# Gathers of u and v rows in runs of three in a transformer kernel with a product-key expert layer

## The chip, the cores and the metric

The kernel runs on one core of one Trainium2 chip. The metric is the device time of one execution in microseconds (us). The engines are PE (TensorE), DVE (VectorE), ACT (ScalarE), POOL (GpSimd) and SP (SyncE), each with its own queue of instructions that it works off in order. They meet through semaphores. 16 DMA engines move data between device memory and SBUF.

## What is computed

256 tokens of width 1024 go through two blocks, all in float32. The change touches the first block only: two layers, each a mixer (differential attention, short convolution, gated linear attention) followed by `peer`, an expert layer. Cut to what matters here:

```
def peer(xn, w_q, keys1, keys2, u, v):
    ...
    v1, i1 = lax.top_k(s1, PEER_TOPK)
    v2, i2 = lax.top_k(s2, PEER_TOPK)
    ...
    experts = (e1 * PEER_NKEYS + e2).reshape(T, hk)        # 8 heads x 16 picks a token
    gates = jax.nn.softmax(sc, axis=-1).reshape(T, hk)
    def block(args):                                       # 128 tokens
        xb, eb, gb = args
        ub = jnp.take(u, eb, axis=0)
        hb = jax.nn.gelu(jnp.einsum('tkd,td->tk', ub, xb), approximate=False)
        vb = jnp.take(v, eb, axis=0)
        return jnp.einsum('tk,tkd->td', gb * hb, vb)
```

For each token 128 rows of `u` and 128 rows of `v`, 1024 floats each, are picked out of tables of 16384 rows. The second block (feed-forward, dilated attention, retention) follows and is the same in both kernels.

## The kernel before

The first block is worked in four stages (`STAGES`: two layers by two tiles of 128 tokens). A stage has 128 picks (`PICKS`: 8 heads of 16), so there are 512 picks n in all. For one pick, one row of `u` and one of `v` is fetched for each of the 128 tokens: an indirect DMA of 512 KB, with a token on each partition.

- POOL issues the gathers. `gather_u(n)` (L2221) writes slot n mod 6 of the ring `urow` (`RING` is 6), after a wait until the dot product of pick n - 6 is done (`u_used`). At the first pick of a head it also waits for the head's expert numbers (`eid_ready`). `gather_v(n)` (L2230) does the same on the ring `vrow` with `v_used`. v lags u by `LAG_V` = 18 picks, since the weight of a pick is known only when its head's dots are done.
- DVE runs `dot(n)` (L1522): the row of u times the token's activations `xn`, summed. Between dots it works pieces of `route` (L1470 to L1517), which finds the next head's expert numbers after picks 6 to 10 of a head; L1517 is its last instruction. After a head's last dot, `weight` (L1535) forms the weights.
- ACT turns a weight into a diagonal matrix (`diagonal`, L2008), at a lag of 19. PE multiplies it with the v row and sums in PSUM (`weighted_row`, L835, four matmuls a row), at a lag of 21, and then gives the slot back (`v_used`).
- The mixer of the next stage is strewn between the picks. `Strewn` runs a piece of it when the loop reaches the slot `BASE[i] + at[name]`. Each engine has its own table: `DVE_AT`, `ACT_AT`, `PE_AT`, `POOL_AT`. `BASE` is -6, 128 and 256 for stages 1, 2 and 3; stage 0's mixer lies ahead of the picks. POOL's own pieces are short: `sum`, `sum2` and `stats` take the inverse square root of a norm (L2163) for which DVE waits at `normed` (L1220), `normed2` (L1220) and `stats2` (L1434); `diff0`, `diff1` (L2202) mask a tile for ACT; `inter` is a root too.
- SP streams the weights of the stages (`half`, 1 MB each) through its own DMA queue.

POOL's loop sets the order of all this on its queue: at step n it issues gather u(n), then gather v(n - 18), then the pieces due at slot n. All gathers leave through one queue of POOL and are counted as queue q0 of the profile.

Of the kernel before, what the change touches and what calls it, by code (L numbers as in the profile page):

```python
# [47 lines left out]
NKEY = 128  # L48
TOPK = 16
RING = 6  # L50
DIAGS = 8


# [110 lines left out]
STAGES = DEPTH * NT  # L164
PICKS = PH * TOPK
LAG_V, LAG_DIAG, LAG_SUM = 18, 19, 21
# [44 lines left out]
def program(nc, a, out, scratch, plan):  # L211
    ctx = ExitStack()
    with ctx:
# [3 lines left out]
        def sem(name):  # L217
            return ctx.enter_context(nc.semaphore(name))
# [17 lines left out]
        def part(*shape, at=None):  # L236
            if at is not None:
                pos[0] = at
            n = math.prod(shape)
            v = arena[:, pos[0]:pos[0] + n]  # L240
            pos[0] += n
            assert pos[0] <= ARENA, pos
            if len(shape) == 1:
                return v
            names = "abcde"[:len(shape)]
            return v.rearrange(f"p ({' '.join(names)}) -> p {' '.join(names)}", **dict(zip(names, shape)))
# [21 lines left out]

        urow = part(RING, D)
        vrow = part(RING, D)  # L270
        score = part(PH, 2, NKEY)
# [45 lines left out]
        h1 = hflat[:, 0:KD * P].rearrange("p (k s) -> p k s", k=KD)  # L317
        diag = hflat[:, KD * P:KD * P + DIAGS * P].rearrange("p (d q) -> p d q", d=DIAGS)
        mid = junk[:, P:2 * P].rearrange("p (a c i) -> p a c i", a=2, c=2)
# [57 lines left out]
        own_dve, own_act, own_pool = sem("own_dve"), sem("own_act"), sem("own_pool")  # L377
        u_ready = [sem(f"u_row_ready_{r}") for r in range(RING)]
        v_ready = [sem(f"v_row_ready_{r}") for r in range(RING)]
        u_used, v_used, diag_ready = sem("u_rows_used"), sem("v_rows_used"), sem("diagonals_ready")  # L380
# [59 lines left out]
        def _(pe):  # L440
# [385 lines left out]
            def weighted_row(n):  # L826
# [5 lines left out]
                pe.wait_ge(diag_ready, n + 1)  # L832
                pe.wait_ge(v_ready[n % RING], 16 * (n // RING + 1))
                for half in range(2):
                    ins = nc.tensor.matmul(pb[:, 2 * t + half, :], diag[:, n % DIAGS, :],  # L835
                                           vrow[:, n % RING, half * CH:(half + 1) * CH],
                                           start=n % PICKS == 0, stop=(n + 1) % PICKS == 0)
# [939 lines left out]
        def _(act):  # L1777
# [225 lines left out]
            def diagonal(n):  # L2003
                u, k = divmod(n, TOPK)
                act.wait_ge(wgt_ready, u + 1)
                if n >= DIAGS:
                    act.wait_ge(v_used, n - DIAGS + 1)
                A.activation(diag[:, n % DIAGS, :], ident, ACT.Copy, scale=wgt[:, u % 4, k:k + 1]).then_inc(diag_ready, 1)  # L2008

# [139 lines left out]
        def _(pool):  # L2149
# [65 lines left out]
            def gather_u(n):  # L2215
                u, k = divmod(n, TOPK)
                if k == 0:
                    pool.wait_ge(eid_ready, u + 1)
                if n >= RING:
                    pool.wait_ge(u_used, n - RING + 1)  # L2220
                G.indirect_dma_start(  # L2221
                    out=urow[:, n % RING, :], out_offset=None, in_=table_u,
                    in_offset=bass.IndirectOffsetOnAxis(ap=eid[:, u % 4, k:k + 1], axis=0)
                ).then_inc(u_ready[n % RING], 16)

            def gather_v(n):
                u, k = divmod(n, TOPK)
                if n >= RING:
                    pool.wait_ge(v_used, n - RING + 1)
                G.indirect_dma_start(  # L2230
                    out=vrow[:, n % RING, :], out_offset=None, in_=table_v,
                    in_offset=bass.IndirectOffsetOnAxis(ap=eid[:, u % 4, k:k + 1], axis=0)
                ).then_inc(v_ready[n % RING], 16)

            def first_block():
                mixers = Strewn(stage, POOL_AT)
                mixers.upto(-1)
                for n in range(STAGES * PICKS):
                    gather_u(n)
                    if n >= LAG_V:  # L2240
                        gather_v(n - LAG_V)
                    mixers.upto(n)
                for n in range(STAGES * PICKS - LAG_V, STAGES * PICKS):
                    gather_v(n)
# [41 lines left out]
            load_gains()  # L2286
            pool.wait_ge(tab_ready, 16)
            first_block()
            for name, L in plan:
                if name == "final":  # L2290
# [165 lines left out]
```

## Time and profile before

| | us |
|---|---|
| median of 3 runs | 3456.35 |
| lowest and highest | 3454.53, 3457.43 |
| the profiled execution | 3452.77 |
| its span, first to last instruction | 3450.9 |
| granted TensorE clock, mean | 0.964 |

| engine | busy us | share of the span |
|---|---|---|
| PE | 3068.3 | 89% |
| DVE | 1333.5 | 39% |
| POOL | 1230.5 | 36% |
| ACT | 569.8 | 17% |

The gathers of u start at 151.5 us and those of v end at 1713.8 us after the start of the span; that is where the change acts. The second block fills the rest. The page cuts the span into 40 slices of 86.3 us, so the gathers fill slices 2 to 20. Busy shares of the whole span mix the two blocks and say little on the first; the tables by windows are the ones to read.

### The profile page before, as it was taken

The page shows a single profiled execution, that of the slowest core. Times are in us where ns is not written, and L with a number is a line of the kernel's source. Part 1 is how long each engine was busy: PE and PEld are TensorE (multiplying, and loading weights), DVE is VectorE, ACT ScalarE, POOL GpSimd, SP SyncE. Part 2 cuts the span into 40 slices and gives each one's busy share as a digit, 9 for nine tenths or more (in the row PEclk, how much of TensorE's full clock was granted, in tenths as well). Part 3 has the DMA queues.
Part 4 walks back from the last instruction along what each step waited for, and adds up shares of the span by engine and source line. Part 5 has one row for each costly group of instructions (what it writes and reads, how often), then busy time and mean ns, then how long its engine had stood idle before and what let it go on. Part 6 is the DMA issues. An engine that isn't in the chain of part 4 may idle for free.

```text
span 3450.9 us, 29921 instructions
## 1 busy us (share of the span) xinstructions
PE 3068.3 (89%) x10668; PEld 1771.5 (51%) x10668; DVE 1333.5 (39%) x3257; ACT 569.8 (17%) x1359; POOL 1230.5 (36%) x1119
## 2 busy tenths in 40 slices
PE   7669887898889989777889999998999999986999
PEld 4334333343334434222377677775776767443676
DVE  3377755766566765666210122231001012023100
ACT  2122212222122222111100011110000001021000
POOL 1177776877678776777600000000000002000000
PEclk9889999999999999999999999999999999998999
DMA  6699999999999999999844455534444434422442
GB/s 210 220 355 401 406 404 405 388 390 406 404 407 392 405 406 403 407 397 379 335 152 146 131 136 138 138 97 161 156 146 142 161 126 159 146 97 73 163 159 97
DMA packets 436757, 883.75 MB, mean 256 GB/s; under 512 B 54475, under 2 KB 219115, under 8 KB 436508
## 3 DMA queue, kind: packets, MB, share of 16 engines
q0 software_dynamic: 150688, 549.37, 40.7%
q1 hardware_dynamic: 282864, 332.52, 29.7%
q8 instruction: 69, 1.13, 0.1%
q10 hardware_dynamic: 3084, 0.31, 0.1%
q14 instruction: 52, 0.43, 0.0%
HBM read 880.95 MB, written 1.16 MB: 256 GB/s over the span
## 4 chain that ended last, share of the span: by engine, by line
PE 57%; POOL 14%; DMA 14%; DVE 7%; issue 5%; ACT 2%; POOLq 0%; DVEq 0%; ACTq 0%; SPq 0%
PE pb L858 18%; DMA arena<-in_peer_v,arena 8%; PE pb L873 7%; POOL arena L2221 7%; PE pb L835 7%; POOL arena L2230 6%; PE pb L472 6%; DMA arena<-in_peer_u,arena 5%; PE pb L928 5%; PE pb L582 4%; PE pb L940 2%; PE pb L491 2%; PE pb L516 1%; DVE arena L1522 1%; PE pb L973 1%
## 5 line engine op out<-in xcount | busy, mean ns | idle before, releaser
L835 PE MATMUL pb<-arena,hT 128*128 128x512 f32 x2048 | 988.9, 616 | 202.6 <-DMA arena<-in_peer_v,arena 168.4
L1522 DVE CUSTOM_DVE_ANT_0 arena<-arena,xn 128x1024 f32<-128x1024 f32 x512 | 629.1, 1235 | 473.2 <-DMA arena<-in_peer_u,arena 472.7
L835 PEld LDWEIGHTS pb<-arena,hT 128*128 128x128 f32 x2048 | 372.0, 193 | 750.4 <-issue 657.4
L2221 POOL DMA_INDIRECT arena<-in_peer_u,arena x512 | 573.1, 1119 | 222.7 <-issue 147.4
L2230 POOL DMA_INDIRECT arena<-in_peer_v,arena x512 | 557.8, 1089 | 203.6 <-issue 120.9
L858 PE MATMUL pb<-hT,arena 128*128 128x256 f32 x2816 | 623.2, 383 | 3.3 <-ACT hT L1794 3.3
L858 PEld LDWEIGHTS pb<-hT,arena 128*128 128x128 f32 x2816 | 540.8, 192 | 95.2 <-issue 17.2
L2163 POOL TENSOR_TENSOR st<-st,mhalf 128x1 f32<-128x1 f32 (+2 forms) x44 | 34.3, 780 | 1540.4 <-DVE st L1147 1368.9
L582 PE MATMUL pb<-arena,hT 128*128 128x512 f32 x768 | 357.7, 610 | 14.0 <-ACT arena L1836 7.3
L1570 DVE TENSOR_TENSOR arena<-arena,pb 128x256 f32<-128x256 f32 x88 | 37.1, 421 | 831.3 <-ACT arena L2036 831.3
L873 PE MATMUL pb<-arena 128*128 128x512 f32 x576 | 253.1, 592 | 0.0
L582 PEld LDWEIGHTS pb<-arena,hT 128*128 128x128 f32 x768 | 147.4, 196 | 196.3 <-issue 175.0
L2008 ACT ACTIVATE hT<-tab,arena 128x128 f32<-128x128 f32 x512 | 171.0, 389 | 171.2 <-DVE arena L1535 129.0
L472 PE MATMUL pb<-arena,hT 128*128 128x512 f32 x448 | 192.7, 592 | 0.8 <-ACT arena L1794 0.8
L873 PEld LDWEIGHTS pb<-arena 128*128 128x128 f32 x576 | 109.4, 190 | 122.4 <-issue 120.5
L928 PE MATMUL pb<-hT,arena 128*128 128x256 f32 x768 | 171.7, 384 | 0.0
L2036 ACT ACTIVATE arena<-pb 128x256 f32<-128x256 f32 x88 | 33.8, 385 | 830.9 <-PE pb L858 830.9
L928 PEld LDWEIGHTS pb<-hT,arena 128*128 128x128 f32 x768 | 147.2, 193 | 21.3 <-issue 1.3
L1836 ACT ACTIVATE arena<-pb 128x512 f32<-128x512 f32 (+3 forms) x164 | 79.3, 483 | 416.5 <-PE pb L928 125.0
L472 PEld LDWEIGHTS pb<-arena,hT 128*128 128x128 f32 x448 | 85.0, 190 | 107.3 <-issue 106.2
L940 PE MATMUL pb<-arena,hT 128*128 128x384 f32 x256 | 85.0, 486 | 0.0
L940 PEld LDWEIGHTS pb<-arena,hT 128*128 128x128 f32 x256 | 47.5, 190 | 30.0
(287 smaller groups left out, 1981.1 us busy)
## 6 DMA issues: line engine op xcount, KB each, us to landing
arena<-in_w_in SPq DMA_DIRECT2D x48, 1024.0 KB, 11.7
arena<-in_ffn_w_gate SPq DMA_DIRECT2D x44, 1024.0 KB, 7.2
arena<-in_ffn_w_up SPq DMA_DIRECT2D x44, 1024.0 KB, 9.7
arena<-in_ffn_w_down SPq DMA_DIRECT2D x44, 1024.0 KB, 5.0
arena<-in_attn_w_in SPq DMA_DIRECT2D x72, 512.0 KB, 7.2
arena<-in_peer_w_q SPq DMA_DIRECT2D x32, 1024.0 KB, 11.7
arena<-in_ret_w_in SPq DMA_DIRECT2D x16, 2048.0 KB, 8.4
arena<-in_w_out SPq DMA_DIRECT2D x16, 1024.0 KB, 11.7
```

The source lines that it names most:

```text
L472: ins = nc.tensor.matmul(o, src[:, k, t * P:(t + 1) * P], wk[:, k, :], start=first and k == 0, stop=last and k == KD - 1)
L582: ins = nc.tensor.matmul(o, h1[:, part * (KD // 2) + k, :], wk[:, k, :], start=part == first and k == 0, stop=part != first and k == KD // ...
L835: ins = nc.tensor.matmul(pb[:, 2 * t + half, :], diag[:, n % DIAGS, :], vrow[:, n % RING, half * CH:(half + 1) * CH], start=n % PICKS == 0 ...
L858: ins = nc.tensor.matmul(o[:, g * SEQ:(g + 1) * SEQ], wk[:, g, k, m * P:(m + 1) * P], hT[:, k, :], start=k == 0, stop=k == KD - 1)
L873: ins = nc.tensor.matmul(pb[:, 2 * t + half, :], ffh[:, s, m, t * P:(t + 1) * P], wd[:, s, m, half * CH:(half + 1) * CH], start=j == 0 and ...
L928: ins = nc.tensor.matmul(o, wk[:, m, k, :], hT[:, k, :], start=k == 0, stop=k == KD - 1)
L940: ins = nc.tensor.matmul(o, hT[:, k, t * P:(t + 1) * P], wv[:, :, k, :], start=k == 0, stop=k == KD - 1)
L1522: V.tensor_tensor_reduce(out=row, in0=row, in1=xn[:, n // PICKS % NT, :], scale=1.0, scalar=0.0, op0=ALU.mult, op1=ALU.add, accum_out=hdot ...
L1836: A.activation(dst, src(bank()), ACT.Copy).then_inc(took[0], 1)
L2008: A.activation(diag[:, n % DIAGS, :], ident, ACT.Copy, scale=wgt[:, u % 4, k:k + 1]).then_inc(diag_ready, 1)
L2221: G.indirect_dma_start(out=urow[:, n % RING, :], out_offset=None, in_=table_u, in_offset=bass.IndirectOffsetOnAxis(ap=eid[:, u % 4, k:k + ...
L2230: G.indirect_dma_start(out=vrow[:, n % RING, :], out_offset=None, in_=table_v, in_offset=bass.IndirectOffsetOnAxis(ap=eid[:, u % 4, k:k + ...
```

## The change

The loop of POOL's `first_block` acts on every third step only. At n = 0, 3, 6, ... it issues the gathers of u for picks n, n + 1, n + 2, and then those of v for picks n - 18, n - 17, n - 16. The last run has two of each (picks 510 and 511). The pieces of the mixer still come at their own step n, after whatever gathers have been issued; nothing else is moved, and the waits in `gather_u` and `gather_v` are as they were. Ring sizes, lags and tables stay.

```
+RUN = RING // 2
...
                 for n in range(STAGES * PICKS):
-                    gather_u(n)
-                    if n >= LAG_V:
-                        gather_v(n - LAG_V)
+                    if n % RUN == 0:
+                        picks = range(n, min(n + RUN, STAGES * PICKS))
+                        for m in picks:
+                            gather_u(m)
+                        for m in picks:
+                            if m >= LAG_V:
+                                gather_v(m - LAG_V)
                     mixers.upto(n)
```

On POOL, where the first gathers of v stand (`st` is the tile of norms, `grow` that of gains; the table `in_peer_u` or `in_peer_v` tells a gather of u from one of v), before:

```order
L2221 DMA arena<-in_peer_u,arena 128x1024 x19
L2230 DMA arena<-in_peer_v,arena 128x1024
L2221 DMA arena<-in_peer_u,arena 128x1024
L2230 DMA arena<-in_peer_v,arena 128x1024
L2221 DMA arena<-in_peer_u,arena 128x1024
L2230 DMA arena<-in_peer_v,arena 128x1024
L2163 TENSOR_TENSOR st<-st,mhalf 128x1
```

and now (lines are one higher, and rows that follow one another are counted):

```order
L2222 DMA arena<-in_peer_u,arena 128x1024 x21
L2231 DMA arena<-in_peer_v,arena 128x1024 x3
L2164 TENSOR_TENSOR st<-st,mhalf 128x1
```

The first gather of v stands behind two more gathers of u; the root of stage 1's `sum` (slot 20) stands behind the same 24 gathers as before.

On POOL around the root of stage 3's `sum` (slot 282), before:

```order
L2221 DMA arena<-in_peer_u,arena 128x1024
L2230 DMA arena<-in_peer_v,arena 128x1024
L2163 TENSOR_TENSOR st<-st,mhalf 128x1
L2160 DMA grow<-in_norm_ffn 128x1024
L2221 DMA arena<-in_peer_u,arena 128x1024
L2230 DMA arena<-in_peer_v,arena 128x1024
L2221 DMA arena<-in_peer_u,arena 128x1024
L2230 DMA arena<-in_peer_v,arena 128x1024
```

and now:

```order
L2222 DMA arena<-in_peer_u,arena 128x1024 x3
L2231 DMA arena<-in_peer_v,arena 128x1024 x3
L2164 TENSOR_TENSOR st<-st,mhalf 128x1
L2161 DMA grow<-in_norm_ffn 128x1024
L2222 DMA arena<-in_peer_u,arena 128x1024 x3
L2231 DMA arena<-in_peer_v,arena 128x1024 x3
```

Since 282 is a multiple of three, the root now stands behind the gathers of steps 283 and 284 as well, four more than before.

## Rows read from the trace of the kernel before

**Rows 1.** The page's second part: gigabytes per second in 40 slices.

```profile
GB/s 210 220 355 401 406 404 405 388 390 406 404 407 392 405 406 403 407 397 379 335 152 146 131 136 138 138 97 161 156 146 142 161 126 159 146 97 73 163 159 97
```

**Rows 2.** The page's fifth part: groups; busy, mean ns | idle before, releaser.

```profile
L1522 DVE CUSTOM_DVE_ANT_0 arena<-arena,xn 128x1024 f32<-128x1024 f32 x512 | 629.1, 1235 | 473.2 <-DMA arena<-in_peer_u,arena 472.7
...
L2221 POOL DMA_INDIRECT arena<-in_peer_u,arena x512 | 573.1, 1119 | 222.7 <-issue 147.4
L2230 POOL DMA_INDIRECT arena<-in_peer_v,arena x512 | 557.8, 1089 | 203.6 <-issue 120.9
```

**Rows 3.** Windows: us; busy PE, PEld, DVE, ACT, POOL (count); clock, DMA share, GB/s.

```profile
480.00:640.00 160.00, 134.57 (x351) 57.82 (x350) 93.38 (x233) 35.98 (x85) 111.09 (x105) 1.00 1.01 397
640.00:740.00 100.00, 91.37 (x445) 42.77 (x443) 70.38 (x166) 27.56 (x59) 81.16 (x65) 0.95 1.01 390
740.00:1050.00 310.00, 269.75 (x697) 117.62 (x698) 200.98 (x522) 75.92 (x205) 224.82 (x208) 0.98 1.03 406
1050.00:1130.00 80.00, 74.63 (x378) 35.84 (x377) 58.73 (x141) 21.06 (x42) 64.70 (x50) 0.93 1.01 391
1130.00:1480.00 350.00, 297.83 (x766) 127.24 (x765) 224.36 (x575) 76.21 (x206) 259.40 (x240) 0.98 1.03 404
1480.00:1700.00 220.00, 163.90 (x335) 57.48 (x334) 129.12 (x317) 41.12 (x111) 167.25 (x161) 0.99 1.00 388
```

**Rows 4.** Gathers of u, issue to landing: windows 1480-1700, 640-680, 900-940 us.

```profile
DMA to landing us min/median/max: 5.3/6.6/8.8
...
DMA to landing us min/median/max: 7.7/9.2/11.2
...
DMA to landing us min/median/max: 13.3/15.7/18.5
```

**Rows 5.** Waits of POOL at gathers: us in total, times, longest us.

```profile
POOL arena L2230 <- PE pb L835: 82.6, 120, 4.8
POOL arena L2221 <- DVE arena L1517: 52.2, 15, 28.4
POOL arena L2221 <- DVE arena L1522: 23.1, 15, 3.1
```

**Rows 6.** Timeline, 186 to 193 us, POOL and DVE: start, us, instruction [idle before].

```profile
187.80 1.99 POOL L2221 DMA_INDIRECT arena<-in_peer_u,arena  x1 [0.30 <-issue]
190.09 1.98 POOL L2221 DMA_INDIRECT arena<-in_peer_u,arena  x1 [0.30 <-issue]
192.38 1.03 POOL L2230 DMA_INDIRECT arena<-in_peer_v,arena  x1 [0.30 <-issue]
...
186.61 1.22 DVE L1522 CUSTOM_DVE_ANT_0 arena<-arena,xn 128x1024 f32<-128x1024 f32 x1
187.75 1.22 DVE L1522 CUSTOM_DVE_ANT_0 arena<-arena,xn 128x1024 f32<-128x1024 f32 x1
188.90 0.08 DVE L1522 DVE_READ_ACCUMULATOR2_ANT arena<- 128x1 f32 x1
```

**Rows 7.** Timeline, 1573 to 1580 us, POOL and DVE, a quiet stretch.

```profile
1573.97 1.01 POOL L2221 DMA_INDIRECT arena<-in_peer_u,arena  x1 [0.30 <-issue]
1575.29 0.94 POOL L2230 DMA_INDIRECT arena<-in_peer_v,arena  x1 [0.30 <-issue]
...
1575.47 1.23 DVE L1522 CUSTOM_DVE_ANT_0 arena<-arena,xn 128x1024 f32<-128x1024 f32 x1 [1.30 <-DMA arena<-in_peer_u,arena]
1578.02 1.23 DVE L1522 CUSTOM_DVE_ANT_0 arena<-arena,xn 128x1024 f32<-128x1024 f32 x1 [1.31 <-DMA arena<-in_peer_u,arena]
```

**Rows 8.** Timeline at five roots: DVE behind POOL's root, at two POOL's own row.

```profile
461.71 1.29 DVE L1220 SCALAR_TENSOR_TENSOR xn<-x,st,grow 128x1024 f32<-128x1024 f32 x1 [2.78 <-POOL st L2163]
...
614.81 1.28 DVE L1220 SCALAR_TENSOR_TENSOR xn<-x,st,grow 128x1024 f32<-128x1024 f32 x1 [3.99 <-POOL st L2163]
...
843.29 1.41 POOL L2163 TENSOR_TENSOR st<-st,mhalf 128x4 f32<-128x4 f32 x1 [0.24 <-DVE st L1429]
...
845.05 0.69 DVE L1434 TENSOR_TENSOR arena<-arena,st 128x512 f32<-128x512 f32 x1
...
1014.24 1.28 DVE L1220 SCALAR_TENSOR_TENSOR xn<-x,st,grow 128x1024 f32<-128x1024 f32 x1 [0.53 <-POOL st L2163]
...
1274.70 1.43 POOL L2163 TENSOR_TENSOR st<-st,mhalf 128x1 f32<-128x1 f32 x1
...
1278.57 1.28 DVE L1220 SCALAR_TENSOR_TENSOR xn<-x,st,grow 128x1024 f32<-128x1024 f32 x1
```

**Rows 9.** Timeline, 631 us, POOL: the longest gather of the trace.

```profile
631.31 3.32 POOL L2230 DMA_INDIRECT arena<-in_peer_v,arena  x1 [0.30 <-issue]
```

## The prediction, made before the changed kernel ran

> **What bounds the kernel now.** I read the page's slices first. From the fourth slice to the eighteenth the core moves 388 to 407 GB/s, against some 150 in the second block [rows 1]: the first block lives on DMA. The windows show how evenly: 406 GB/s from 740 to 1050 us and 404 from 1130 to 1480 us, at a DMA share of 1.03, and less in four other stretches, 397, 390, 391 and 388 [rows 3]. At 406 GB/s a row gather of 524,288 bytes takes 1.29 us. So DMA is the bound wherever its queue is full, and the question is where it runs dry. The time from issue to landing tells that. It is 15.7 us around 920 us, 9.2 us after 640 us, and 6.6 us, at least 5.3, from 1480 to 1700 us [rows 4]. In the last stretch about one row lies in front of a new one: DMA has no store of work there, and each delay at the issuer is lost.
>
> The issuer is POOL. A gather at its shortest takes 0.94 us and is followed by 0.30 us of issue [rows 7], 1.24 us together, barely under the 1.29 us of DMA. In the mean it takes 1.12 and 1.09 us [rows 2]. What lengthens it is the dot on DVE. At 187.80 us a gather starts just behind a dot's start (187.75 us), takes 1.99 us and ends 0.8 us after that dot (188.98 us) [rows 6]. The gather meets the dot some 0.1 us after its start, is held until the dot is over, and then needs 0.8 us more. From 1480 to 1700 us POOL is busy for 167.3 us with 161 instructions, with 161 x 0.30 of issue 215.6 of 220 us: 4.4 us free, 0.16 us for six gathers. From 740 to 1050 us the same sum leaves 22.8 us (0.66 us for six) and from 1130 to 1480 us 18.6 us (0.47 us) [rows 3]. POOL is thus a close second everywhere and the bound in the last stretch. Its waits for slots and numbers are few: 82.6, 52.2 (28.4 of it at the start) and 23.1 us [rows 5].
>
> If DMA ran at 406 GB/s in all six windows, 160 x 9/406 + 100 x 16/406 + 80 x 15/406 + 350 x 2/406 + 220 x 18/406 = 22 us would be saved [rows 3]. That is the ceiling of any gain; the bytes stay the same.
>
> **The change, part by part.**
>
> *Capacity.* The same 1024 gathers, and in both orders a slot is wanted again 12 gathers after it was issued. So the twelve rows in flight stay possible, and POOL may not run less far ahead on the whole. What moves is the second and third u of a run, one and two gathers earlier, and the first and second v, two and one later. POOL waits for a v slot 120 times and for a u slot 15 times [rows 5]; the third u of a run now waits, if at all, ahead of three v. I take 0: the u waits are 23.1 us in total, half of them at most would hit a moved u, and they fall where the store of work is deep. Bounds: -5 us (u early while v is held) and +12 us.
>
> *Expert numbers.* At a head's first pick POOL waits 15 times for L1517 [rows 5]. For a third of the heads that pick is the third of a run, and two v's that were issued before the wait now stand behind it; for a third it is one v. 14 waits outside the start take 23.8 us, in stretches where DMA has a store. Two rows are 2.6 us of a store of some 6 us or more (15.7 or 9.2 us less the 5.3 us of an empty queue [rows 4]). Covered: 0; if not, at most 14 x 1.3 = +18 us.
>
> *The first v.* It stands behind two more u, at the place where gathers come every 2.29 us (187.80, 190.09, 192.38 [rows 6]). It is needed by PE three picks later. 0; bounds 0 and +4.6 us.
>
> *Roots.* Those at slots that are no third step of a run move behind more gathers, at 1.24 us each: four more for stage 1's `sum2` (DVE waits 2.78 us now, then 7.7), two more for stage 2's `sum` (3.99, then 6.5), four more for stage 2's `stats` (root ends at 844.70 and is read at 845.05, so +4.6), four more for stage 3's `sum` (0.53, then 5.5), two more for stage 3's `sum2`, which ends 2.4 us before DVE reads it: nothing [rows 8]. Added idle of DVE: 5.0 + 2.5 + 4.6 + 5.0 = 17 us, and PE's transposes behind it. POOL goes on meanwhile with its twelve slots, and DVE has 473 us of idle time to catch up in [rows 2]. DMA moves about 406 GB/s from 740 to 1050 us with a 4 us wait just before it, so such a stall is covered as long as the store is deep. I take 0, upper bound +17 us.
>
> *Dots against gathers.* The u rows now land in threes. A dot keeps POOL's gather out for up to 1.2 us. Today a dot comes alone every 2.55 us in the quiet stretch, with gathers of 1.01 and 0.94 us: the two have fallen into step and hardly touch [rows 7]. In the window's mean, route included, a gather is 167.25/161 - 0.94 = 0.10 us longer than its shortest, 0.59 us for six. In a run the first dot holds a gather by half its length in the mean, 0.58 us, since a gather comes every 1.24 us. The second dot starts 1.29 us after the first, the released gather's successor arrives 1.24 us after the release, and waits 0.05 us; the third likewise. Sum 0.68 us. But where DVE is late, dots follow each other at 1.14 us (186.61, 187.75 [rows 6]). Then the successor arrives 0.1 us into the next dot but one and is held for its whole length: gathers every 2.29 us, 1.05 us lost [rows 6]. Route makes DVE late once a head, that is once in 5.3 runs: 0.2 us. Together 0.88 against 0.59 us, +0.29, of which 0.16 us is free time: about +0.1 us for a run. The starved stretches (640 to 740, 1050 to 1130, 1480 to 1700 us) hold 65 + 50 + 161 = 276 POOL instructions, 46 runs: **+4 to +5 us**. Bounds: one lost beat in each of the 46 runs, 46 x 1.05 = +48 us; below, all of the 0.59 us saved in 27 runs, -16 us.
>
> *The end.* The last u leaves one gather earlier, and the final 18 v as before: 0.
>
> The sum against the profiled execution: 3452.8 + 4 = 3456.8 us. That execution lay 3.6 us under the median of the three runs, so I forecast **3460 us** as a median. A measurement of this kernel can tell about 0.2% (7 us) from no change, so this is "within".
>
> **The rivals.**
>
> *Bursts starve POOL (slower).* The forecast's lost beat comes once a head; it comes more often if mixer pieces also leave DVE late, so that two or three dots follow at 1.14 us. For it: the burst at 186 us shows the 2.29 us rhythm, and one gather was held 3.32 us in the present order [rows 9]. Against: pieces stand between dots, so late dots seldom touch. The point from which it decides is the free time, 0.16 us a run in the last stretch, 0.5 to 0.66 elsewhere. With one lost beat in every second run, 0.52 us, it costs 46 x 0.52 = 24 us: 3480 us. With one in each it costs 48 us in the starved runs and 0.4 to 0.5 us in each of the other 120: some +100 us, which I give little.
>
> The Trainium skill, "SBUF — State Buffer", section "Who interferes with whom", says that an operation of VectorE with two SBUF inputs and one of GpSimd that reads SBUF lock each other out of a shared port for the whole instruction, whoever comes first. The trace agrees in the 1.99 us gather. By this rule alone each dot would hold one gather at most and no burst would be worse than its dots apart; the 3.32 us gather, which outlasts a dot's end, speaks against it.
>
> *Bursts spare POOL (faster).* If the dots of a run hold one gather instead of three, and mixer pieces of 2.3 us fall into the free v half, the 0.59 us shrinks, and u rows that come early let DVE route sooner. Half of the 22 us ceiling is then a fair size: 3456 - 11 = 3445 us. For it: in a stretch without step, three single dots would hold gathers 3 x 0.5 us. Against: in the last stretch they are in step already.
>
> *The covers fail (slower).* Roots +17 and numbers +18 us at most; with a third of both, 12 us, plus 4: 3472 us. It would show as dips of GB/s at 460, 610, 845 and 1015 us.
>
> *The order changes nothing.* If POOL's waits on single slots spread the gathers out again, u and v alternate in effect, at 3456 us.
>
> **How the numbers follow.** Forecast with the last rival, 3450 to 3463: 0.43. Bursts starve POOL: 0.25. Covers fail: 0.10. Bursts spare POOL: 0.22. Median forecast 3460. The range must reach both sides: 3443 leaves out the best part of the gains (0.07), 3489 the worst of the starving (0.1). Faster by over 0.2%: 0.22; within: 0.43; slower: 0.35.
>
> **What would show it.** GB/s from 740 to 1480 us should stay at 404 to 406, and landing times there stay over 9 us. From 1480 to 1700 us the rate should be 383 to 390, and the mean gather 1.04 to 1.10 us. DVE's waits at L1220 should grow to about 7.7, 6.5 and 5.5 us. If the mean gather of the whole trace goes over 1.2 us, bursts starve POOL; under 1.05 us, they spare it. I am wrong if DMA's rate in full stretches itself moves, which nothing in the trace gives a reason for.

## The result and the profile after

| | before | changed |
|---|---|---|
| median us | 3455.44 (4 runs) | 3485.8 (4 runs, 3483.23 to 3491.74) |
| ratio, 95% interval | 1 | 1.009 (1.0072 to 1.0107) |
| profiled execution | 3452.77 | 3491.74, the slowest of the four |
| mean granted TensorE clock | 0.964 | 0.950 |

The changed kernel is slower by 30 us, 0.9%. The forecast was 3460 us, "within 0.2%"; the time lies in the range, close to the rival in which the bursts starve POOL (3480 us). Times here and below are medians of the runs in the fast state; two kernels with the maximum, below, had one far slower run each (3717 and 7140 us), which is left out. In the profiled execution the last gather of v starts at 1753.4 us instead of 1713.8: all of the loss lies in the first block.

The page's slices and groups, changed kernel (lines are one higher; L1523 is the dot, L2222 the gather of u, L2231 that of v):

```profile
GB/s 209 232 353 394 406 404 404 359 400 380 400 390 362 388 393 397 392 387 379 362 160 144 120 148 136 139 126 133 144 159 142 146 143 156 161 96 72 154 162 100
...
L1523 DVE CUSTOM_DVE_ANT_0 arena<-arena,xn 128x1024 f32<-128x1024 f32 x512 | 625.4, 1235 | 398.5 <-DMA arena<-in_peer_u,arena 394.6
L2222 POOL DMA_INDIRECT arena<-in_peer_u,arena x512 | 590.0, 1152 | 258.6 <-issue 137.2
L2231 POOL DMA_INDIRECT arena<-in_peer_v,arena x512 | 563.0, 1100 | 191.5 <-issue 126.0
```

From the eighth slice on, those that had moved 403 to 407 GB/s [rows 1] now move 380 to 400, and two others have fallen from 388 to 359 and from 392 to 362. The gathers are busy 22 us longer than before (1153.0 against 1130.9 us, [rows 2]) for the same work.

The windows of the changed kernel (busy PE, PEld, DVE, ACT, POOL with counts; clock, DMA share, GB/s):

```profile
480.00:640.00 160.00, 132.28 (x343) 57.95 (x342) 93.68 (x236) 33.15 (x78) 113.25 (x101) 0.98 1.00 388
740.00:1050.00 310.00, 265.09 (x666) 116.91 (x665) 188.19 (x499) 66.90 (x183) 212.96 (x198) 0.93 1.00 391
1050.00:1130.00 80.00, 67.67 (x263) 30.77 (x262) 55.60 (x119) 21.44 (x47) 63.67 (x49) 0.91 0.98 368
1130.00:1480.00 350.00, 301.38 (x868) 136.56 (x866) 216.73 (x563) 82.09 (x212) 258.68 (x230) 0.95 1.01 391
1480.00:1700.00 220.00, 162.92 (x319) 65.10 (x320) 135.45 (x353) 40.37 (x104) 171.57 (x160) 0.91 0.99 379
```

Against [rows 3] the two long stretches that had run at DMA's full rate lost most: 406 to 391 GB/s and 404 to 391. In bytes that is 310 x 15/406 + 350 x 13/406 = 23 us of work left undone there. In the first of the two the gathers are no longer than before (212.96/198 = 1.08 us for an instruction of POOL, 224.82/208 = 1.08 before); what grew is POOL's time outside them, from 22.8 us to 310 - 212.96 - 198 x 0.30 = 37.6 us. Its waits for u slots there rose from 5.2 to 21.1 us.

From issue to landing of a gather of u, changed kernel, first from 1480 to 1700 us, then from 900 to 940 us (least, median, most):

```profile
DMA to landing us min/median/max: 5.3/6.0/6.7
...
DMA to landing us min/median/max: 10.8/12.4/14.0
```

Both are shorter than before (6.6 and 15.7 us, [rows 4]): fewer rows lie in front of a new one.

POOL's waits at gathers, changed kernel (us in total, times, longest):

```profile
POOL arena L2222 <- DVE arena L1518: 67.5, 17, 27.5
POOL arena L2231 <- PE pb L836: 65.4, 100, 4.2
POOL arena L2222 <- DVE arena L1523: 53.9, 40, 5.5
```

Against [rows 5] the waits for expert numbers grew by 15 us and those for a u slot by 31 us; those for a v slot fell by 17 us.

DVE's instructions behind POOL's roots, changed kernel, timeline:

```profile
466.24 1.28 DVE L1221 SCALAR_TENSOR_TENSOR xn<-x,st,grow 128x1024 f32<-128x1024 f32 x1 [11.04 <-POOL st L2164]
...
618.93 1.28 DVE L1221 SCALAR_TENSOR_TENSOR xn<-x,st,grow 128x1024 f32<-128x1024 f32 x1 [7.75 <-POOL st L2164]
...
860.40 0.69 DVE L1435 TENSOR_TENSOR arena<-arena,st 128x512 f32<-128x512 f32 x1 [12.05 <-POOL st L2164]
...
1033.84 1.28 DVE L1221 SCALAR_TENSOR_TENSOR xn<-x,st,grow 128x1024 f32<-128x1024 f32 x1 [9.09 <-POOL st L2164]
```

Forecast were 7.7, 6.5, 4.6 and 5.5 us. While DVE waits no dot runs, so the gathers ahead of the root are not held: those from 1024.73 to 1032.19 us take 0.94 us each. But there are seven of them, where four more and the former 0.53 us had been counted; POOL's queue stands further back when DVE gets there. Ahead of the root at 466 us POOL also waits 1.62 and 1.78 us for v slots.

Finally two runs of the quiet stretch, in which the first kernel's gathers and dots had fallen into step [rows 7]. POOL and then DVE, changed kernel:

```profile
1599.42 1.81 POOL L2231 DMA_INDIRECT arena<-in_peer_v,arena  x1 [0.30 <-PE pb L836]
1601.54 0.99 POOL L2222 DMA_INDIRECT arena<-in_peer_u,arena  x1 [0.30 <-issue]
1602.83 1.03 POOL L2222 DMA_INDIRECT arena<-in_peer_u,arena  x1 [0.30 <-issue]
1604.17 0.94 POOL L2222 DMA_INDIRECT arena<-in_peer_u,arena  x1 [0.30 <-issue]
1605.41 0.94 POOL L2231 DMA_INDIRECT arena<-in_peer_v,arena  x1 [0.30 <-PE pb L836]
1606.66 0.94 POOL L2231 DMA_INDIRECT arena<-in_peer_v,arena  x1 [0.30 <-issue]
1607.90 1.90 POOL L2231 DMA_INDIRECT arena<-in_peer_v,arena  x1 [0.30 <-issue]
...
1599.19 1.23 DVE L1523 CUSTOM_DVE_ANT_0 arena<-arena,xn 128x1024 f32<-128x1024 f32 x1 [5.78 <-DMA arena<-in_peer_u,arena]
1600.49 1.22 DVE L1523 CUSTOM_DVE_ANT_0 arena<-arena,xn 128x1024 f32<-128x1024 f32 x1
1601.83 1.23 DVE L1523 CUSTOM_DVE_ANT_0 arena<-arena,xn 128x1024 f32<-128x1024 f32 x1
1607.77 1.23 DVE L1523 CUSTOM_DVE_ANT_0 arena<-arena,xn 128x1024 f32<-128x1024 f32 x1 [4.71 <-DMA arena<-in_peer_u,arena]
```

The three dots of a run come in one burst. The first holds a gather for almost its whole length (1.81 and 1.90 us instead of 0.94), the other two for 0.05 to 0.09 us. A run takes 1607.90 - 1599.42 = 8.48 us, where DMA would need 6 x 1.29 = 7.7 us. These two runs are not the rule: of the 26 gathers in this place (third v of a run) from 1480 to 1700 us, 7 take over 1.5 us, and their mean is 1.25 us. Over the whole window a gather takes 171.57/160 = 1.07 us, so the six of a run are 0.79 us longer than six of 0.94 us, against 0.59 us in the kernel before.

### The profile page after: what moved, and what is told of

It reads as the page before. It is cut to its first block, busy times and chain, and to the rows that moved or that the text cites. A ratio compares the mean times of both kernels' runs of the same rounds, so it can differ in the third digit from the quotient of the medians.

```text
span 3489.8 us, 29921 instructions
## 1 busy us (share of the span) xinstructions
PE 3082.3 (88%) x10668; PEld 1793.7 (51%) x10668; DVE 1328.6 (38%) x3257; ACT 572.6 (16%) x1359; POOL 1248.8 (36%) x1119
## 4 chain that ended last, share of the span: by engine, by line
PE 57%; POOL 15%; DMA 12%; DVE 9%; issue 6%; ACT 1%; DVEq 0%; POOLq 0%; SPq 0%; ACTq 0%
PE pb L859 18%; DMA arena<-in_peer_v,arena 8%; POOL arena L2222 8%; PE pb L836 8%; PE pb L874 7%; POOL arena L2231 6%; PE pb L473 6%; PE pb L929 5%; PE pb L583 4%; DMA arena<-in_peer_u,arena 3%; PE pb L941 2%; DVE arena L1523 2%; PE pb L492 2%; PE pb L517 1%; PE pb L974 1%
## 5 line engine op out<-in xcount | busy, mean ns | idle before, releaser
L836 PE MATMUL pb<-arena,hT 128*128 128x512 f32 x2048 | 1007.4, 636 | 220.6 <-DMA arena<-in_peer_v,arena 188.1
L836 PEld LDWEIGHTS pb<-arena,hT 128*128 128x128 f32 x2048 | 397.5, 202 | 757.3 <-issue 672.5
L1523 DVE CUSTOM_DVE_ANT_0 arena<-arena,xn 128x1024 f32<-128x1024 f32 x512 | 625.4, 1235 | 398.5 <-DMA arena<-in_peer_u,arena 394.6
L2222 POOL DMA_INDIRECT arena<-in_peer_u,arena x512 | 590.0, 1152 | 258.6 <-issue 137.2
L2231 POOL DMA_INDIRECT arena<-in_peer_v,arena x512 | 563.0, 1100 | 191.5 <-issue 126.0
L583 PE MATMUL pb<-arena,hT 128*128 128x512 f32 x768 | 357.8, 610 | 12.3 <-ACT arena L1837 6.0
L583 PEld LDWEIGHTS pb<-arena,hT 128*128 128x128 f32 x768 | 147.7, 197 | 195.9 <-issue 176.0
L473 PE MATMUL pb<-arena,hT 128*128 128x512 f32 x448 | 192.7, 592 | 0.8 <-ACT arena L1795 0.8
L473 PEld LDWEIGHTS pb<-arena,hT 128*128 128x128 f32 x448 | 85.0, 190 | 107.3 <-issue 106.2
L941 PEld LDWEIGHTS pb<-arena,hT 128*128 128x128 f32 x256 | 47.5, 190 | 30.0
```

The lines of the kernel that those rows point to most:

```text
L473: ins = nc.tensor.matmul(o, src[:, k, t * P:(t + 1) * P], wk[:, k, :], start=first and k == 0, stop=last and k == KD - 1)
L583: ins = nc.tensor.matmul(o, h1[:, part * (KD // 2) + k, :], wk[:, k, :], start=part == first and k == 0, stop=part != first and k == KD // ...
L941: ins = nc.tensor.matmul(o, hT[:, k, t * P:(t + 1) * P], wv[:, :, k, :], start=k == 0, stop=k == KD - 1)
L1523: V.tensor_tensor_reduce(out=row, in0=row, in1=xn[:, n // PICKS % NT, :], scale=1.0, scalar=0.0, op0=ALU.mult, op1=ALU.add, accum_out=hdot ...
L2222: G.indirect_dma_start(out=urow[:, n % RING, :], out_offset=None, in_=table_u, in_offset=bass.IndirectOffsetOnAxis(ap=eid[:, u % 4, k:k + ...
L2231: G.indirect_dma_start(out=vrow[:, n % RING, :], out_offset=None, in_=table_v, in_offset=bass.IndirectOffsetOnAxis(ap=eid[:, u % 4, k:k + ...
```

## The experiments

Each group of four kernels was measured beside runs of the kernel before: median 3452.2 us for the first four, 3454.86 for the next four, 3452.99 for the last four. The loss is the difference to that median, the interval that of the ratio.

| kernel | median us | loss us | ratio, 95% |
|---|---|---|---|
| roots back, runs of three | 3478.81 | +26.6 | 1.0066 to 1.0090 |
| roots late, alternating | 3457.75 | +5.5 | 1.0011 to 1.0031 |
| runs cut at heads | 3480.49 | +28.3 | 1.0072 to 1.0100 |
| runs cut at heads, roots back | 3465.69 | +13.5 | 1.0024 to 1.0046 |
| runs of two, roots back | 3462.99 | +8.1 | 1.0018 to 1.0036 |
| three v first, roots back | 3537.59 | +82.7 | 1.0227 to 1.0268 |
| half dots, alternating | 3435.29 | -19.6 | 0.9935 to 0.9961 |
| half dots, runs of three, roots back | 3436.58 | -18.3 | 0.9938 to 0.9963 |
| maximum and half dots, alternating | 3439.36 | -13.6 | 0.9952 to 0.9977 |
| maximum and half dots, runs, roots back | 3440.32 | -12.7 | 0.9951 to 0.9977 |
| split dots, alternating | 3445.45 | -7.5 | 0.9964 to 0.9984 |
| split dots, runs of three, roots back | 3448.81 | -4.2 | 0.9978 to 0.9996 |

**Are the late roots the loss?** The first theory was that the dips behind the roots hold most of it. One kernel puts the mixer pieces of the changed kernel back to their places among the gathers:

```
                         picks = range(n, min(n + RUN, STAGES * PICKS))
-                        for m in picks:
-                            gather_u(m)
-                        for m in picks:
-                            if m >= LAG_V:
-                                gather_v(m - LAG_V)
-                    mixers.upto(n)
+                        run = [(gather_u, m) for m in picks] + [(gather_v, m - LAG_V) for m in picks if m >= LAG_V]
+                        for k, (gather, m) in enumerate(run):
+                            gather(m)
+                            if k % 2:
+                                mixers.upto(n + k // 2)
```

> Runs of three as in the changed kernel, but each of POOL's mixer pieces stands behind as many gathers as in the kernel before (after the second, fourth or sixth gather of a run). Changed kernel: 3485.8 us, +30 against 3455.4. Theory R (the late roots stall DVE, DVE gives back no u slots, DMA runs dry): the dips at 620-660, 860-900, 1040-1080 and 1280 us hold some 22 us of the 30, so about 3463 to 3468 us, with DVE's waits on the roots back at 14 and 1 us. Theory B (u rows in threes bunch the dots, and these hold POOL's gathers): the loss stays, 3480 to 3486 us.

The other keeps the alternating order and only delays the pieces:

```
                     gather_u(n)
                     if n >= LAG_V:
                         gather_v(n - LAG_V)
-                    mixers.upto(n)
+                    if n % 3 == 2:
+                        for m in range(n - 2, n + 1):
+                            mixers.upto(m)
```

> The reverse: gathers alternate one by one as in the kernel before, but POOL's mixer pieces come only after each third step, behind as many gathers as in the changed kernel. Theory R: +15 to +22 us, 3470 to 3477 us, with DVE waits on roots of 7 to 12 us each. Theory B: 3455 to 3459 us.

Neither run bears the theory out. Putting the roots back gave 4 us of 30 (+26.6 after +30.4, less than the spread of the two); delaying them alone cost 5.5 us. In the second kernel DVE waits nearly twice as long as before at the roots of `normed` (14.1 us in six waits before):

```profile
DVE xn L1220 <- POOL st L2163: 26.9, 8, 6.5
```

With the waits at `stats2` (1.0 us before, 5.5 now) that is 17 us of added idle time, of which 5.5 us show in the time. The first kernel is no clean removal of the late roots: their places are back, but DVE still waits 25.8 us at `normed` and `normed2` and 14.3 us at `stats2` (40.6 and 19.3 us in the changed kernel), not the 14 and 1 us expected. Its gathers are as slow as ever:

```profile
L2222 POOL DMA_INDIRECT arena<-in_peer_u,arena x512 | 597.0, 1166 | 242.2 <-issue 142.5
L2231 POOL DMA_INDIRECT arena<-in_peer_v,arena x512 | 560.9, 1095 | 187.2 <-issue 121.4
```

597.0 + 560.9 = 1157.9 us, 27 us more than before [rows 2], at a loss of 26.6 us. That the two numbers agree is chance, as the next kernels show. The rates with the roots back:

```profile
740.00:1050.00 310.00, 269.55 (x687) 119.42 (x686) 193.24 (x509) 67.21 (x186) 223.97 (x202) 0.95 1.02 399
1130.00:1480.00 350.00, 301.90 (x860) 134.63 (x858) 222.85 (x587) 82.09 (x215) 259.97 (x235) 0.95 1.02 401
1480.00:1700.00 220.00, 162.12 (x316) 64.69 (x317) 131.98 (x325) 40.09 (x102) 171.85 (x159) 0.91 0.99 376
```

The two full stretches are nearly whole again (399 and 401 GB/s; 391 and 391 in the changed kernel), which leaves 310 x 7/406 + 350 x 3/406 = 8 us undone there; the last stretch is at 376. This profiled execution is the kernel's fastest (3476.14 us) and that of the changed kernel its slowest, so the medians, 7 us apart, differ by less than these windows do.

**Are the held v gathers the loss?** Runs that begin anew at each head keep the wait for expert numbers at the first place of a run:

```
-                    if n % RUN == 0:
-                        picks = range(n, min(n + RUN, STAGES * PICKS))
+                    if n % TOPK % RUN == 0:
+                        picks = range(n, min(n + RUN, (n // TOPK + 1) * TOPK))
```

> Runs of three that begin anew at each head (3, 3, 3, 3, 3, 1), so that the wait for a head's expert numbers never stands ahead of v gathers whose turn was before it. Mixer pieces after the run, as in the changed kernel; which of them are late changes with the cut: those of slots 228 and 282 then stand one and two steps early in a run. Theory N (v held behind the wait for numbers costs 5 to 10 us): 3476 to 3481 us. If the numbers cost nothing: 3483 to 3489 us.

> Both mended: runs cut at the heads and mixer pieces behind as many gathers as before. What is left over 3455.4 us is the price of the bursts alone. Theory R with N: 3456 to 3460 us. Theory B: 3475 us or more. My own forecast of that term was +4 to +5 us.

Alone, the cut brings nothing that can be told from the spread (+28.3 after +30.4). With the roots back it brings 13 us (+13.5 after +26.6), to 3465.69 us, between what the two theories had said. The two repairs do not add up: 4 and 2 us singly, 17 us together. The cut also moves the runs against the mixer pieces (and leaves one pick in six runs alone), so its 13 us are not all the price of waits for numbers. Why the two need each other was not settled.

Half of a ring against a third of it, with the pieces in place (`RUN = 2`):

> Runs of two instead of three, mixer pieces behind as many gathers as in the kernel before. Of runs of three with the pieces in place +26.6 us were left (3478.8 against 3452.2). If the loss grows with the length of the burst (dots that touch each other, or PE's bursts and pauses), two should give a third to a half of it, +8 to +13 us. If already any departure from strict turns costs it, +20 us or more. A run of two divides a head of 16, so the wait for numbers never stands ahead of v gathers; that alone would give the +13.5 us of the runs cut at heads.

+8.1 us, the low end of what a loss that grows with the burst was to give. Its profiled execution, its slowest (span 3465.5 us), shows the stretch from 740 us back at DMA's rate and the last one not (that from 1130 us is at 398 GB/s):

```profile
740.00:1050.00 310.00, 268.20 (x692) 119.02 (x692) 199.04 (x519) 76.47 (x205) 224.99 (x206) 0.97 1.03 405
1480.00:1700.00 220.00, 154.59 (x314) 59.23 (x315) 128.49 (x316) 39.00 (x101) 171.81 (x159) 0.95 0.99 375
```

Three v ahead of three u:

```
-                        run = [(gather_u, m) for m in picks] + [(gather_v, m - LAG_V) for m in picks if m >= LAG_V]
+                        run = [(gather_v, m - LAG_V) for m in picks if m >= LAG_V] + [(gather_u, m) for m in picks]
```

> Runs of three with the three v ahead of the three u, mixer pieces behind as many gathers as before. Same bursts, but a u that waits for a slot or for expert numbers no longer holds back v gathers whose turn in the alternating order was before it. Theory H (held v gathers are the loss): +5 to +12 us. Theory B (the bursts themselves, by dots that hold gathers or by PE's pauses): +22 to +30 us, as with u first (+26.6).

Neither: +82.7 us, three times the loss. Two waits that had been short fill the gap (PE's for the diagonals was 32.9 us before, POOL's for a v slot 82.6 us [rows 5]):

```profile
PE pb L836 <- ACT hT L2009: 163.7, 51, 12.5
...
POOL arena L2231 <- PE pb L836: 172.6, 139, 9.6
```

PE can start a head only when the head's weights are there, that is after its last dot. With v first, the u rows of those dots stand behind v gathers that wait for slots which PE gives back only as it works. That would be a loop in which each waits for the other; it fits the two waits and was not tested. The run says nothing on what v gathers lose by waiting behind u.

**What the kernels of runs have in common.** From the fifth part of each page, the gathers of u and v together, in the profiled executions (the idle time holds some 0.30 us of issue for each gather, and POOL's waits):

| kernel | profiled us | gathers busy us | idle before them us |
|---|---|---|---|
| before | 3452.77 | 1130.9 | 426.3 |
| changed | 3491.74 | 1153.0 | 450.1 |
| roots back | 3476.14 | 1157.9 | 429.4 |
| cut at heads | 3477.58 | 1155.5 | 432.8 |
| cut at heads, roots back | 3466.47 | 1154.7 | 420.5 |
| runs of two, roots back | 3467.51 | 1155.3 | 423.1 |
| three v first, roots back | 3538.95 | 1153.7 | 493.9 |
| half dots, alternating | 3435.29 | 1027.7 | 514.0 |
| half dots, runs of three | 3438.43 | 1030.4 | 519.0 |

The change of the two columns together follows the time within 7 us. The gathers are longer by nearly the same 22 to 27 us in all six kernels of runs with whole dots, while these lose between 8 and 83 us: what sets them apart is how long POOL waits. The kernel cut at heads with the roots back shows it best, 24 us more in its gathers at a loss of 13.5 us:

```profile
L2222 POOL DMA_INDIRECT arena<-in_peer_u,arena x512 | 579.3, 1132 | 212.9 <-issue 146.7
L2231 POOL DMA_INDIRECT arena<-in_peer_v,arena x512 | 575.4, 1124 | 207.6 <-issue 122.8
```

**Is it DVE or PE?** The changed kernel has two more differences that could be causes: DVE's dots come in threes, and PE works in bursts with pauses, at a lower granted clock. Halving the dots tells them apart (half of the dot product is left out, in both orders):

```
-                row = urow[:, n % RING, :]
+                row = urow[:, n % RING, 0:D // 2]
...
-                V.tensor_tensor_reduce(out=row, in0=row, in1=xn[:, n // PICKS % NT, :], scale=1.0, scalar=0.0,
+                V.tensor_tensor_reduce(out=row, in0=row, in1=xn[:, n // PICKS % NT, 0:D // 2], scale=1.0, scalar=0.0,
```

> The kernel before with each dot product over 512 of 1024 elements; the other half of the dot is left out, so the picks' weights differ. It is the base for the next run. A dot then takes about 0.65 us instead of 1.23, so POOL's gathers are held less: the mean gather should fall from 1.105 to about 1.01 us and the time by 5 to 15 us, to the full rate of DMA at most (the ceiling was 22 us).

> Runs of three with the pieces in place, and dots over 512 of 1024 elements (the other half left out). Against the alternating kernel with half dots. Theory D (DVE is the cause: dots that hold gathers, and u slots that come back late): the loss falls from 26.6 to under 10 us. Theory P (PE's bursts and pauses, a lower granted clock and late v slots): it stays at 20 us or more.

With half dots, runs of three lose 1.3 us against the alternating order instead of 26.6. PE's clock is as it was with whole dots: the mean granted clock is 0.951 in the runs and 0.967 in the alternating order, at no more than these 1.3 us. So the price of runs comes with DVE's whole dots. The half dots gained 19.6 us in the alternating order, a little more than the 5 to 15 us expected. The gathers have become equal (runs with half dots):

```profile
L2231 POOL DMA_INDIRECT arena<-in_peer_v,arena x512 | 515.7, 1007 | 277.2 <-PE pb L836 174.9
L2222 POOL DMA_INDIRECT arena<-in_peer_u,arena x512 | 514.7, 1005 | 241.8 <-issue 130.5
```

What half dots give back is 100 us of POOL's time in gathers, and POOL then waits 116 to 121 us longer for slots. In such slack a run's longer waits can vanish as well as its longer gathers, so the run does not tell how the 26.6 us divide between them.

**Does DVE hold the gathers, or is it late with the slots?** Half dots also spare DVE time. So the second half of a row gets an operation of about the same length that has one input only, ahead of the half dot (the other half of the dot is left out again):

```
+                V.max(urow[:, n % RING, 1008:1016], urow[:, n % RING, D // 2:D // 2 + 448]).then_inc(own_dve, own.one())
                 V.tensor_tensor_reduce(out=row, in0=row, in1=xn[:, n // PICKS % NT, 0:D // 2], scale=1.0, scalar=0.0,
```

> Alternating order. DVE takes the largest eight values of 448 elements of the row's second half, an operation with one input, and then the dot over the first half only (half of the dot is left out). DVE should be busy with a row for about as long as before (some 1.2 us), but only the half dot, 0.6 us, has two inputs. Base for the next run: between 3435 us (half dots) and 3455 us (the kernel before), some 3440 us if holding of gathers is what the other half of a dot costs.

> The same rows on DVE with runs of three and the pieces in place. Half dots had made the loss by runs vanish (+1.3 us, where full dots lost 26.6). Theory D1 (dots hold POOL's gathers): the loss against the alternating kernel with the same rows stays under 10 us, since holding is still halved. Theory D2 (DVE's time for three rows in a row makes u slots come back late): 18 us or more, since that time is back.

The loss by runs stays away: 3440.32 against 3439.36 us. In the runs (L1523 is the maximum, L1524 the half dot, L2223 the gather of u):

```profile
L2223 POOL DMA_INDIRECT arena<-in_peer_u,arena x512 | 514.5, 1005 | 281.1 <-issue 118.6 <-DVE arena L1518 84.6 <-DVE arena L1524 77.9
L1524 DVE CUSTOM_DVE_ANT_0 arena<-arena,xn 128x512 f32<-128x512 f32 x512 | 351.0, 686 | 0.0
L1523 DVE MAX8 arena<-arena 128x8 f32<-128x448 f32 x512 | 319.6, 624 | 388.4 <-DMA arena<-in_peer_u,arena 383.8
```

DVE spends 686 + 624 = 1310 ns on a row, no less than the 1235 ns of a whole dot, and POOL waits 77.9 us for u slots, more than the 53.9 us of the changed kernel. Yet a gather takes 1.005 us. So DVE's time alone does not make runs dearer than turns, and what holds POOL is the two-input operation, not DVE's being busy. The time is not free: the maximum makes both orders some 6 us slower than half dots alone (-13.6 after -19.6, -12.7 after -18.3). In this kernel's timeline a gather that starts beside a maximum is not held:

```profile
921.52 0.93 POOL L2232 DMA_INDIRECT arena<-in_peer_v,arena  x1 [0.30 <-issue]
...
921.53 0.62 DVE L1523 MAX8 arena<-arena 128x8 f32<-128x448 f32 x1
...
922.07 0.67 DVE L1524 CUSTOM_DVE_ANT_0 arena<-arena,xn 128x512 f32<-128x512 f32 x1
```

Counted over the timeline by what DVE runs 0.1 us after a gather's start, the 222 gathers that meet a maximum take 0.95 us in the mean and the 189 that meet a half dot 1.10 us. In the changed kernel the 383 that meet a whole dot take 1.37 us, the other 641 0.98 us.

The Trainium skill says the same of this hardware, "SBUF — State Buffer", section "Who interferes with whom": a VectorE operation with two SBUF inputs and a GpSimd operation that reads SBUF lock each other out, and one with at most a single SBUF input does not, outside the modes in which it uses two ports. The trace agrees, with 0.95 us where a gather meets the maximum against 1.37 us where it meets a whole dot.

**A repair.** If holding is the cost, dots in two pieces should help both orders. Each half has its own sum, added once a head, and ACT's `gelu` waits for that addition. Nothing is left out:

```
+                for half, sums in ((0, hdot), (1, hdot2)):
+                    cols = slice(half * D // 2, (half + 1) * D // 2)
+                    row = urow[:, n % RING, cols]
+                    ins = V.tensor_tensor_reduce(out=row, in0=row, in1=xn[:, n // PICKS % NT, cols], scale=1.0,
+                                                 scalar=0.0, op0=ALU.mult, op1=ALU.add,
+                                                 accum_out=sums[:, n // TOPK % 4, n % TOPK:n % TOPK + 1])
...
+                if n % TOPK == TOPK - 1:
...
+                    V.tensor_tensor(hdot[:, u % 4, :], hdot[:, u % 4, :], hdot2[:, u % 4, :], ALU.add
+                                    ).then_inc(dots_summed, 1)
```

> Nothing left out. Alternating order, each dot as two operations over 512 elements with sums of their own, and one small addition per head. A gather can slip in between the halves, so none is held for more than some 0.6 us. Theory D1: the mean gather falls from 1.105 to about 1.05 us and the time by 3 to 12 us, to 3443 to 3452 us. Theory D2: DVE has some 0.1 us more per row, 0 to +3 us.

> Nothing left out. Runs of three with the pieces in place (+26.6 us with whole dots) and the dots split in two. Theory D1: +5 to +14 us against the kernel before. Theory D2: +25 us or more.

With split dots the alternating order takes 3445.45 us, 7.5 us less than the kernel before, and is the fastest complete kernel of this study. The runs take 3448.81 us, 4.2 us less than the kernel before where +5 to +14 us were expected: their price has fallen from 26.6 to 3.4 us. In the alternating kernel with split dots (L1526 the half dots, L2235 the gather of u):

```profile
L1526 DVE CUSTOM_DVE_ANT_0 arena<-arena,xn 128x512 f32<-128x512 f32 x1024 | 672.6, 697 | 423.6 <-DMA arena<-in_peer_u,arena 421.5
...
L2235 POOL DMA_INDIRECT arena<-in_peer_u,arena x512 | 529.3, 1034 | 248.1 <-issue 143.2 <-DVE arena L1519 74.1 <-DVE arena L1526 30.8
```

DVE works 44 us more on the dots than before (672.6 against 629.1, [rows 2]) and POOL's gathers of u 44 us less (529.3 against 573.1), those of v 23 us less.

## Why the prediction was off, step by step

The range holds the result because it had been drawn wide enough for the rival of 3480 us. The forecast's own account, no change and 3450 to 3463 us, did not come true.

- **What bounds the kernel.** Right: DMA where its queue is full, POOL's issue where it is not, and POOL a close second. Half dots shorten the gathers and spare DVE time, and moved the time by 20 us, close to the 22 us that were called the ceiling; with DVE's time put back (the maximum) 14 us remain.
- **Dots against gathers: the first step that failed.** The mechanism was right. The size for one run was near: 0.88 us longer than six shortest gathers were forecast for the last stretch, 0.79 us measured in the changed kernel and 171.85/159 x 6 - 5.64 = 0.84 us with the roots back, against 0.59 us before. What failed is where it was charged: in the 46 runs of the starved stretches only, less the free time, +4 to +5 us in all. The longer gathers, 22 to 27 us, are spread over all 171 runs (0.13 to 0.16 us for a run). With the other causes mended as far as was tried (cut at heads, roots back) the loss is 13.5 us, with runs of two 8.1 us.
- **Roots, expert numbers and capacity: the second step, each taken as 0.** Put back together, the roots' places and the order at the heads bring 17 us of the 30 (+13.5 instead of +30.4); singly they bring 4 and 2. POOL's waits grew by 15 us for numbers and by 14 us net for slots (31 more for u, 17 fewer for v), above the bound of 12 us. A u that waits stops the v behind it: from 740 to 1050 us the gathers were no longer than before, POOL waited 21.1 instead of 5.2 us for u slots, and the rate fell from 406 to 391 GB/s. How the 17 us divide among the three stays open. In size they come near the rival "the covers fail" (+12 us), whose dips after 610, 845 and 1015 us did come.
- **Roots, in detail.** DVE waits 11.0, 7.8, 12.1 and 9.1 us where 7.7, 6.5, 4.6 and 5.5 were forecast. The gathers that the change puts ahead of a root were counted on top of the former wait, as if POOL's queue stood where it had; it stood further back. In the changed kernel the waits at all roots grow from 15 to 60 us, not by 17. Where they did grow by 17 us, in the kernel with late roots alone, 5.5 us showed in the time: mostly covered, not wholly. The 4 us wait that was to show the cover "just before" 740 us lies at 614 us, in a stretch at 397 GB/s.
- **The held gathers.** Gathers of over 1.8 us, held for most of a dot, rise from 54 to 81 in the changed kernel and to 74 with the roots back, and make up the 22 us and most of the 27; shorter ones add little. That is the forecast's lost beat, 20 and 27 more of them over the 32 heads of the block, where one a head had been assumed. The rival's sign, a mean gather over 1.2 us, did not come: it was set too high, since 22 to 27 us over 1024 gathers are only 0.02 to 0.03 us each.
- **"DMA's full rate stays at 404 to 406"** was wrong. A store of 6 us or more was taken as cover for anything. It fell from 15.7 to 12.4 us from issue to landing around 920 us and did not run out there, yet the rate of the window fell too; which moments of the window lost it was not looked into.
- **The faster rival** was right that the dots of a run meet fewer gathers (383 instead of 430 gathers meet a dot 0.1 us after their start), but the ones that are met are held longer (1.37 instead of 1.28 us in the mean).

## What to carry to other kernels

Where the engine that issues gathers works at nearly the pace of DMA, add up what it spends in them and what it waits before them, and compare both with the kernel before: here each way of making runs added 22 to 27 us to the gathers, and the idle time before them, from 6 us less to 68 us more, set the losses apart (8 to 83 us). A longer burst of one kind puts its waits ahead of the other kind. Two-input operations of VectorE on SBUF held gathers here; in two pieces they held them less, in both orders. A few microseconds of a timeline show how a hold comes about, not how large it is in the mean: in the two runs shown at 1600 us one gather alone is held for 0.87 and 0.96 us, where the window's mean for all six gathers of a run is 0.79 us.

## What the runs showed of the hardware that was not expected

- A gather can be held through several dots in a row. With the roots back, DVE runs dots at 1041.55, 1042.69 and 1043.84 us, and the gather at 1042.54 us takes 3.33 us. That is rare: 7 of this kernel's 1024 gathers take over 2.1 us. What decides was not tried.

```profile
1042.54 3.33 POOL L2222 DMA_INDIRECT arena<-in_peer_u,arena  x1 [0.30 <-issue]
...
1041.55 1.20 DVE L1523 CUSTOM_DVE_ANT_0 arena<-arena,xn 128x1024 f32<-128x1024 f32 x1
1042.69 1.21 DVE L1523 CUSTOM_DVE_ANT_0 arena<-arena,xn 128x1024 f32<-128x1024 f32 x1
1043.84 1.21 DVE L1523 CUSTOM_DVE_ANT_0 arena<-arena,xn 128x1024 f32<-128x1024 f32 x1
```

- With PE's bursts and pauses goes a lower mean granted clock, from 0.96 to about 0.95 in the kernels with three u first (0.950, 0.948, 0.951, 0.954) and 0.938 with three v first. It does not follow the loss: 0.948 at 26.6 us, 0.951 with half dots at a price of 1.3 us.
